# A different order for the first units of a single-core HGRN2 and Conformer layer on Trainium2

## The chip, the cores and the metric

The kernel runs on one core of one Trainium2 chip. The metric is device time in microseconds for one execution. A core has a matrix engine (PE, TensorE), a vector engine (DVE), a scalar engine (ACT, ScalarE), a general engine (POOL, GpSimd), and SP, which here only issues transfers. Each runs its own list of instructions in order and waits on semaphores for the others.

## The reference

One layer with a 512 x 2048 input, all in float32:

```python
h = rmsnorm(x, pre_norm_g)
proj = h @ w_in                                  # 2048 x 7168
q, fz, iv, gate_a, u, ug, gate_b = split(proj)
o_a = hgrn2_mixer(q, fz, iv, ...) * silu(gate_a) # 8 heads; iv are the values
o_b = conformer_conv(u, ug, ...) * silu(gate_b)  # a = u * sigmoid(ug), causal
                                                 # depthwise convolution of width 31,
                                                 # LayerNorm, swish
y = concatenate([o_a, o_b]) @ w_out
x = x + rmsnorm(y, post_norm_g)
```

## The kernel before

**Precision.** Every float32 product is made of three matmuls of rounded parts: high by high, high by low, low by high. ScalarE rounds a block of weights (`w_hi`, one copy of 128x1024), GpSimd subtracts that from the raw block (`w_lo`), and TensorE multiplies.

**Units.** The input projection is a list of units of 128x1024 weights. Units 0 to 3 are the gate columns (`UG`) and value columns (`U`) of the first channel tile of the convolution, two halves each; TensorE takes them in two passes over the tokens, with the transposes of `x` between. The list `UNITS` then goes on with the other seven channel tiles j. A conv unit (`UG` or `U`, j, half) is 24 matmuls of 128x512. Between the conv units stand value units (`V`), 12 matmuls each: they compute the values `iv` of all heads by a Strassen-like scheme of seven block products P1, P2, P5, P7, P6, P3, P4 of four units each. Before the change the list runs, from unit 4 on: UG half 0, P1 unit 0, UG half 1, P1 unit 1, U half 0, P1 unit 2, U half 1, P1 unit 3, all with j = 1, then j = 2 from unit 12 with the units of P2, and so on up to `N_HEAD` = 60. The heads and the output projection follow.

**What orders a unit n.** Its raw weights are loaded by SP (`conv_load`), once the low part of the unit that had this raw buffer before is done. ScalarE's rounding (`hi_unit` or `v_hi_unit`) waits for the load and for TensorE to have finished unit n-3 (a ring of four). GpSimd's subtraction (`lo_unit`) waits for the rounding, and TensorE's products wait for the subtraction (`lo_done`). A `UG` unit with half 0 also waits until the gate of the tile before has been taken out of its bank (`ug_taken`). That takes a chain: ScalarE makes |g|, exp and ln (L663, L665, L667), VectorE combines them with the bank (L1206, gives `ug_taken`), and ScalarE takes an exp (L809). VectorE multiplies that with U (L1211), and does the 31 taps of the convolution (L1158, L1162), shared out over the following units by `share_taps`.

**Between the units.** ScalarE makes three copies of 128x2048 for the scheme's sums: `v_minus` (L736), `v_first` (L738) and `v_then` (L740); the rounding of unit 4 stands after the first, and after the third the small functions of the lower bounds (L743 to L746), for which VectorE does a few 128x8 steps between. GpSimd has, beside the subtractions, twelve `affine_select` steps for masks (two after each of six units, L545 and L547), a memset, the accumulating transfers of weights (`ADDS_AFTER`, L589) and of token sums (`S_ADDS_AFTER`, L568). The first sum transfer reads `v_minus` and adds to `v_then`, so it waits for `v_then`.

Of the kernel before, what the change touches and what calls it, by code (L numbers as in the profile page):

```python
# [27 lines left out]
def build_layer(nc, x, pre_norm_g, post_norm_g, w_in, lb_logits, hg_norm_g, dw_kernel, dw_bias,  # L28
                conv_ln_g, conv_ln_b, w_out, out):
    fp32, fp32r, i8 = mybir.dt.float32, mybir.dt.float32r, mybir.dt.int8  # L30
    ALU, ACT, AX = mybir.AluOpType, mybir.ActivationFunctionType, mybir.AxisListType
# [7 lines left out]
    J = W_B // P  # L39
    KT = D // P  # L40
# [3 lines left out]
    RING = 4  # L44
# [11 lines left out]
    UNITS = [("UG", 0, 0), ("UG", 0, 1), ("U", 0, 0), ("U", 0, 1)]  # L56
    for j in range(1, J):
        conv = [(name, j, half) for name in ("UG", "U") for half in range(2)]
        vals_now = [("V",) + step for step in V_STEPS[4 * (j - 1):4 * j]]
        UNITS += conv + vals_now if j == J - 1 else [unit for both in zip(conv, vals_now) for unit in both]  # L60
    N_HEAD = len(UNITS)
    UNIT_AT = {unit: n for n, unit in enumerate(UNITS)}

# [55 lines left out]
    def v_added_to(kind, u):  # L119
# [11 lines left out]
                    16: ("first", "early_low_hi", 32), 20: ("first", "early_low_lo", 48),  # L131
                    30: ("then", "late_high_hi", 64), 33: ("then", "late_high_lo", 80),
                    38: ("first", "early_high_hi", 64), 41: ("first", "early_high_lo", 80)}
    ADDS_AFTER = {RING: ("P5", KT // 4 - 1)}
    for u in range(KT // 4):
        ADDS_AFTER[UNIT_AT["V", "P5", u] + 1] = ("P6", u)
        ADDS_AFTER[UNIT_AT["V", "P6", u] + 2] = ("P4", u)
# [6 lines left out]
    def share_taps(j, first, counts):  # L144

        w = 0
        for s, k in enumerate(counts):
            TAPS_AT.setdefault(first + s, []).append((j, w, w + k))
            w += k

    for j in range(J):
        share_taps(j, UNIT_AT["U", j, 1] + 1, (5, 3, 6, 3, 6, 3, 5) if j == 0 else (1, 6, 3, 6, 2, 6, 2, 5)
                   if j < J - 2 else (2, 7, 7, 8, 7) if j == J - 2 else (2, 3, 3, 3))


# [22 lines left out]
    with ctx:  # L178
# [325 lines left out]
        def _(pool):  # L504
# [3 lines left out]
            def link(ins):  # L508

                count[0] += 1  # L510
                ins.then_inc(pool_c, 1)
                pool.wait_ge(pool_c, count[0])
# [14 lines left out]
            def mask_step(n, second):  # L527

                if n < 3:
                    w = mask[:, MID_AT[n]:MID_AT[n + 1]].rearrange("p (g w) -> p g w", g=GROUPS)
                    first, then = [[-GROUP, GROUPS], [0, MID_W[n]]], [[GROUP, GROUPS], [0, MID_W[n]]]
                    low, base = -RUN * n, RUN * (n + 1) - 1
                elif n < 5:
                    m, at = ((4, FOUR_MASK), (2, TWO_MASK))[n - 3]
                    w = mask[:, at:at + P // 2].rearrange("p (g m) -> p g m", m=m)
                    first, then = [[-2 * m, P // (2 * m)], [0, m]], [[2 * m, P // (2 * m)], [0, m]]
                    low, base = 0, m - 1
                else:  # L540
                    w = near_mask.rearrange("p (g m) -> p g m", m=2)
                    first, then = [[-2, P // 2], [0, 2]], [[2, P // 2], [1, 2]]
                    low, base = 0, 0
                if not second:
                    return g.affine_select(out=w, in_=w, pattern=first, compare_op=ALU.is_ge, fill=0.0, base=low,  # L545
                                           channel_multiplier=1)
                return g.affine_select(out=w, in_=w, pattern=then, compare_op=ALU.is_ge, fill=0.0, base=base,  # L547
                                       channel_multiplier=-1)
# [49 lines left out]
            for n in range(RING, N_HEAD):  # L598
                if n in V_RAW:
                    lo_unit(n, n % RING, V_RAW[n] % RING)  # L600
                else:
                    v_lo_unit(n, UNITS[n][2])
                if 4 <= n < 10:
                    link(mask_step(n - 4, False))
                    link(mask_step(n - 4, True))
                if n == 12:
                    g.memset(probs, 0.0).then_inc(masks_ready, 1)
                if n in ADDS_AFTER:
                    v_add_weights(*ADDS_AFTER[n])
                if UNITS[n][1:] in V_SIDE:  # L610
                    v_side_rest(*UNITS[n][1:])
                if n in S_ADDS_AFTER:
                    v_add_tokens(*S_ADDS_AFTER[n])
# [33 lines left out]
        def _(act):  # L647
            A = nc.scalar.activation
# [86 lines left out]
            act.wait_ge(x_lo, 2 * KT)  # L735
            A(v_minus, late_low_lo, ACT.Copy, scale=-1.0).then_inc(v_turned, 1)  # L736
            hi_unit(RING, 0, 1)
            A(v_first, late_low_hi, ACT.Copy, scale=-1.0).then_inc(v_turned, 1)  # L738
            act.wait_ge(par_t, 1)
            A(v_then, late_low_hi, ACT.Copy, scale=-1.0).then_inc(v_turned, 1)  # L740

            act.wait_ge(lb_v, 1)
            A(lbw[:, 0:H], lbw[:, 0:H], ACT.Exp).then_inc(lb_s, 1)  # L743
            act.wait_ge(lb_v, 5)
            A(lbp[:, 0:H], lbw[:, H:2 * H], ACT.Ln, scale=-1.0, bias=1.0).then_inc(lb_s, 1)
            A(lbw[:, 3 * H:4 * H], lbw[:, 2 * H:3 * H], ACT.Ln).then_inc(lb_s, 1)  # L746
# [33 lines left out]
            def v_keep(kind, row, col):  # L780
# [4 lines left out]
                for n in range(2):  # L785
                    A(v_block(row, col, n), by_head(bank(4 + n)), ACT.Copy).then_inc(v_kept, 1)

            for n in range(2, N_HEAD + 2):
                unit = UNITS[n] if n < N_HEAD else None
                if unit and unit[1:] in V_SIDE:  # L790
                    v_side_rounded(*unit[1:])
                if unit and unit[0] == "V":
                    v_hi_unit(n, *unit[1:])
                elif n > RING and unit:
                    r = V_RAW[n]
                    hi_unit(n, n % RING, r // RING, raw=r % RING)
                elif not unit:
                    hi_unit(n, n % RING, (n - NO_RAW) // RING)
                s = n - 2
                before = UNITS[s - 1] if s else None  # L800
                if before and before[0] == "UG" and before[2] == 1:
                    j = before[1]
                    act.wait_ge(unit_done, s)
                    if j:
                        act.wait_ge(u_taken, j)
                    softplus_of_abs(bank(0), glu, ug_s, 3 * j)
                if s >= 2 and UNITS[s - 2][0] == "UG" and UNITS[s - 2][2] == 1:
                    act.wait_ge(ug_taken, UNITS[s - 2][1] + 1)
                    A(glu, glu, ACT.Exp).then_inc(glu_ready, 1)  # L809
                if before == ("V", "P1", 3):  # L810
                    v_keep("P1", 0, 0)
                    v_keep("P1", 1, 0)
                v_turn(s)
                if s >= 2 and UNITS[s - 2][0] == "UG" and UNITS[s - 2][2] == 1:
                    j, r = UNITS[s - 2][1], UNITS[s - 2][1] % 2
                    if j >= 2:
                        act.wait_ge(tap_done, TAPS * (j - 1))
                        A(mix[:, (H + j - 2) * T:(H + j - 1) * T], bank(2 + r), ACT.Copy).then_inc(y_kept, 1)
                    A(tap[:, r * (TAPS + 1):(r + 1) * (TAPS + 1)], par3[:, 0:TAPS + 1, j], ACT.Copy).then_inc(tap_ready, 1)
# [1088 lines left out]
```

## Time and profile before

| | us |
|---|---|
| median of 3 runs (863.19 to 864.01) | 864.01 |
| the profiled execution's own time | 860.58 |
| its span, first to last instruction | 858.9 |
| TensorE busy in the span | 844.8 |
| VectorE, ScalarE, GpSimd busy | 643.2, 446.7, 402.7 |

The profile is of one execution. Busy times are sums over a span in which the engines work side by side; what sets the end is read from who waits for whom.

### The profile page before, as it was taken

How to read it: one execution, taken by the hardware profiler on the slowest of the kernel's cores; microseconds unless marked ns; L12 is line 12 of the kernel's file. 1: busy time of each engine (PE TensorE's matmuls, PEld its weight loads, DVE VectorE, ACT ScalarE, POOL GpSimd, SP SyncE). 2: the span in 40 equal slices, each digit the busy share in tenths (PEclk: the TensorE clock that was granted, in tenths of full speed). 3: DMA queues.
4: the chain of work that ended last, by engine and by line, in shares of the span. 5: the costliest groups of instructions: out<-in, count | busy, mean ns of one | idle time of the engine just before them, and what ended most of it. 6: DMA issues, size and time to landing. Idle time of an engine off the chain costs nothing.

```text
span 858.9 us, 12144 instructions
## 1 busy us (share of the span) xinstructions
PE 844.8 (98%) x4162; PEld 708.8 (83%) x4162; DVE 643.2 (75%) x1033; ACT 446.7 (52%) x692; POOL 402.7 (47%) x209
## 2 busy tenths in 40 slices
PE   8999999999999999999999999999999999999996
PEld 7978888888888888888888888888888888888885
DVE  5569779998989994957758486684947893787557
ACT  7853444453432357646647564574656842554442
POOL 3688778799747345242533425244242444032000
PEclk9999999999999999999999999999999999999999
DMA  9989876879405224141331324223231257888945
GB/s 310 257 213 244 224 156 155 196 172 214 123 26 146 80 69 123 50 123 50 98 98 49 98 64 117 63 79 92 62 109 49 77 163 201 225 144 173 270 195 196
DMA packets 127135, 119.15 MB, mean 139 GB/s; under 512 B 3408, under 2 KB 102009, under 8 KB 124537
## 3 DMA queue, kind: packets, MB, share of 16 engines
q1 hardware_dynamic: 117289, 88.24, 33.7%
q0 software_dynamic: 9056, 25.17, 15.9%
q10 hardware_dynamic: 752, 5.25, 1.6%
q8 instruction: 22, 0.36, 0.2%
q14 instruction: 16, 0.13, 0.0%
HBM read 103.96 MB, written 4.19 MB: 126 GB/s over the span
## 4 chain that ended last, share of the span: by engine, by line
PE 95%; ACT 2%; DVE 1%; DMA 1%; issue 0%; DVEq 0%; SPq 0%; ACTq 0%
PE banks L1700 20%; PE banks L1702 19%; PE banks L1701 19%; PE banks L1733 6%; PE banks L1732 6%; PE banks L1734 6%; PE banks L1843 3%; PE banks L1844 3%; PE banks L1845 3%; PE banks L1643 1%; PE banks L1764 1%; PE banks L1754 1%; PE banks L1770 1%; PE banks L1798 1%; PE banks L1773 1%; DVE h_lo L1095 1%
## 5 line engine op out<-in xcount | busy, mean ns | idle before, releaser
L525 POOL TENSOR_TENSOR w_lo<-w_raw,w_hi 128x1024 fp32r<-128x1024 f32 x122 | 309.1, 2541 | 320.7 <-ACT w_hi L659 300.6
L1700 PE MATMUL banks<-h_hi,w_hi 128*128 128x512 f32 x736 | 291.2, 396 | 2.1 <-DVE work L1206 2.1
L1702 PE MATMUL banks<-h_hi,w_lo 128*128 128x512 f32 x736 | 286.7, 390 | 0.0
L1701 PE MATMUL banks<-h_lo,w_hi 128*128 128x512 f32 x736 | 286.5, 389 | 0.0
L1162 DVE SCALAR_TENSOR_TENSOR banks<-work,tap,banks 128x512 f32<-128x512 f32 x238 | 179.8, 755 | 7.9
L1700 PEld LDWEIGHTS banks<-h_hi,w_hi 128*128 128x128 f32 x736 | 138.3, 188 | 30.4 <-DVE work L1206 2.3
L1702 PEld LDWEIGHTS banks<-h_hi,w_lo 128*128 128x128 f32 x736 | 138.1, 188 | 29.2
L659 ACT ACTIVATE w_hi<-w_raw 128x1024 fp32r<-128x1024 f32 x104 | 109.4, 1052 | 100.7 <-PE banks L1702 57.5
L1701 PEld LDWEIGHTS banks<-h_lo,w_hi 128*128 128x128 f32 x736 | 138.3, 188 | 28.0 <-issue 0.5
L1843 PE MATMUL banks<-w_hi,h_hi 128*128 128x512 f32 x128 | 50.8, 397 | 0.0
L1845 PE MATMUL banks<-w_hi,h_lo 128*128 128x512 f32 x128 | 49.9, 390 | 0.0
L1844 PE MATMUL banks<-w_lo,h_hi 128*128 128x512 f32 x128 | 49.8, 389 | 0.0
L1732 PE MATMUL banks<-w_hi,sides 128*128 128x512 f32 x128 | 49.8, 389 | 0.0
L1733 PE MATMUL banks<-w_lo,sides 128*128 128x512 f32 x128 | 49.8, 389 | 0.0
L1734 PE MATMUL banks<-w_hi,sides 128*128 128x512 f32 x128 | 49.8, 389 | 0.0
L1000 ACT ACTIVATE w_hi<-w_raw 128x1024 fp32r<-128x1024 f32 x24 | 25.1, 1056 | 34.5 <-PE banks L1845 21.1
L1513 DVE TENSOR_TENSOR w_lo<-w_raw,w_hi 128x1024 fp32r<-128x1024 f32 x22 | 26.8, 1223 | 20.3 <-ACT w_hi L1000 20.3
L555 POOL TENSOR_TENSOR w_lo<-gates,w_hi 128x1024 fp32r<-128x1024 f32 x12 | 31.5, 2624 | 12.7 <-ACT w_hi L759 12.7
L1732 PE MATMUL banks<-w_hi,h_hi 128*128 128x512 f32 x96 | 37.3, 389 | 0.0
L1733 PE MATMUL banks<-w_lo,h_hi 128*128 128x512 f32 x96 | 37.3, 389 | 0.0
L1734 PE MATMUL banks<-w_hi,h_lo 128*128 128x512 f32 x96 | 37.3, 389 | 0.0
L1393 DVE COPY_PREDICATED work<-mask,banks 128x192 f32<-128x192 int8 (+2 forms) x48 | 14.6, 304 | 27.6 <-PE banks L1764 20.2
(232 smaller groups left out, 1302.1 us busy)
## 6 DMA issues: line engine op xcount, KB each, us to landing
w_raw<-in_w_in SPq DMA_DIRECT2D x112, 512.0 KB, 3.7
w_raw<-in_w_out SPq DMA_DIRECT2D x32, 512.0 KB, 5.3
gates<-in_w_in POOLq DMA_DIRECT2D x12, 512.0 KB, 8.1
work<-in_w_out POOLq DMA_DIRECT2D x12, 512.0 KB, 10.2
work<-h_hi POOLq DMA_DIRECT2D x4, 1024.0 KB, 9.9
work<-h_lo POOLq DMA_DIRECT2D x4, 1024.0 KB, 10.3
mix<-in_x ACTq DMA_DIRECT2D x4, 1024.0 KB, 10.6
out_y<-mix SPq DMA_DIRECT2D x3, 1024.0 KB, 3.9
```

Source lines behind the costliest of these rows:

```text
L525: g.tensor_tensor(w_lo[:, a], w_raw[:, r * UW:(r + 1) * UW], w_hi[:, a].bitcast(fp32), ALU.subtract).then_inc(lo_done, 1)
L659: A(w_hi[:, a], w_raw[:, raw * UW:(raw + 1) * UW], ACT.Copy).then_inc(hi_done, 1)
L1162: V.scalar_tensor_tensor(dst, src, tp[:, w:w + 1], acc, ALU.mult, ALU.add).then_inc(tap_done, 1)
L1700: mm(o, wh, hh, start=kt == 0, stop=False)
L1701: mm(o, wh, hl, start=False, stop=False)
L1702: ins = mm(o, wl, hh, start=False, stop=kt == KT - 1)
L1732: mm(bank(b + n), ah, w_hi[:, w], start=first, stop=False)
L1733: mm(bank(b + n), ah, w_lo[:, w], start=False, stop=False)
L1734: ins = mm(bank(b + n), al, w_hi[:, w], start=False, stop=last)
L1843: mm(o, ah, w_hi[:, w], start=first and k == 0, stop=False)
L1844: mm(o, ah, w_lo[:, w], start=False, stop=False)
L1845: ins = mm(o, al, w_hi[:, w], start=False, stop=last and k == 1)
```

## The change

Units 4 to 11 change places in pairs: the P1 unit of each pair now stands ahead of the conv unit. Nothing is added or removed. ScalarE rounds unit 5 ahead of the loop, and the third copy `v_then` moves from ahead of the first gate's chain to behind its last exp; the small functions of the lower bounds move ahead of the second copy. On GpSimd the mask steps begin two units later, the memset one unit later, and the last of the four P5 weight additions one unit later. The taps of the first two tiles are shared out anew, with the same totals of 31.

```diff
         vals_now = [("V",) + step for step in V_STEPS[4 * (j - 1):4 * j]]
-        UNITS += conv + vals_now if j == J - 1 else [unit for both in zip(conv, vals_now) for unit in both]
+        first, then = (vals_now, conv) if j == 1 else (conv, vals_now)
+        UNITS += conv + vals_now if j == J - 1 else [unit for both in zip(first, then) for unit in both]
...
-    ADDS_AFTER = {RING: ("P5", KT // 4 - 1)}
+    ADDS_AFTER = {RING + 1: ("P5", KT // 4 - 1)}
...
-        share_taps(j, UNIT_AT["U", j, 1] + 1, (5, 3, 6, 3, 6, 3, 5) if j == 0 else (1, 6, 3, 6, 2, 6, 2, 5)
+        share_taps(j, UNIT_AT["U", j, 1] + 1, (2, 6, 3, 6, 3, 6, 2, 3) if j == 0
+                   else (5, 2, 6, 3, 6, 3, 6) if j == 1 else (1, 6, 3, 6, 2, 6, 2, 5)
                    if j < J - 2 else (2, 7, 7, 8, 7) if j == J - 2 else (2, 3, 3, 3))
...
-                if 4 <= n < 10:
-                    link(mask_step(n - 4, False))
-                    link(mask_step(n - 4, True))
-                if n == 12:
+                if 6 <= n < 12:
+                    link(mask_step(n - 6, False))
+                    link(mask_step(n - 6, True))
+                if n == 13:
                     g.memset(probs, 0.0).then_inc(masks_ready, 1)
...
             A(v_minus, late_low_lo, ACT.Copy, scale=-1.0).then_inc(v_turned, 1)
             hi_unit(RING, 0, 1)
-            A(v_first, late_low_hi, ACT.Copy, scale=-1.0).then_inc(v_turned, 1)
-            act.wait_ge(par_t, 1)
-            A(v_then, late_low_hi, ACT.Copy, scale=-1.0).then_inc(v_turned, 1)
-
             act.wait_ge(lb_v, 1)
             A(lbw[:, 0:H], lbw[:, 0:H], ACT.Exp).then_inc(lb_s, 1)
+            A(v_first, late_low_hi, ACT.Copy, scale=-1.0).then_inc(v_turned, 1)
             act.wait_ge(lb_v, 5)
...
+            hi_unit(RING + 1, 1, 1)
+
             for n in range(2, N_HEAD + 2):
-                unit = UNITS[n] if n < N_HEAD else None
+                unit = UNITS[n] if n < N_HEAD and n not in (RING, RING + 1) else None
...
-                elif n > RING and unit:
+                elif n >= RING and unit:
...
-                elif not unit:
+                elif n >= N_HEAD:
...
                     A(glu, glu, ACT.Exp).then_inc(glu_ready, 1)
+                if s == 3:
+                    act.wait_ge(par_t, 1)
+                    A(v_then, late_low_hi, ACT.Copy, scale=-1.0).then_inc(v_turned, 1)
```

## Rows read from the trace of the kernel before

**Rows 1.** The page: engine busy time; and the clock of the core.
```profile
PE 844.8 (98%) x4162; PEld 708.8 (83%) x4162; DVE 643.2 (75%) x1033; ACT 446.7 (52%) x692; POOL 402.7 (47%) x209
...
core 0: 858.9 us, clock 0.998
```

**Rows 2.** Waits of PE: who waited for whom, us in total, times, longest.
```profile
PE banks L1700 <- DVE work L1206: 2.1, 1, 2.1
```

**Rows 3.** Timeline of PE: start, duration, instruction, [idle before, releaser].
```profile
41.95 1.12 PE L1643 MATMUL banks<-h_lo,w_hi 128*128 128x256 f32 x8
42.91 1.12 PE L1643 MATMUL banks<-h_hi,w_lo 128*128 128x256 f32 x8
46.12 0.50 PE L1700 MATMUL banks<-h_hi,w_hi 128*128 128x512 f32 x1 [2.10 <-DVE work L1206]
...
51.70 0.39 PE L1732 MATMUL banks<-w_hi,h_hi 128*128 128x512 f32 x1
...
54.42 0.39 PE L1700 MATMUL banks<-h_hi,w_hi 128*128 128x512 f32 x1
...
59.86 0.39 PE L1732 MATMUL banks<-w_hi,h_hi 128*128 128x512 f32 x1
```

**Rows 4.** Timeline of ACT over the same stretch.
```profile
37.50 1.04 ACT L659 ACTIVATE w_hi<-w_raw 128x1024 fp32r<-128x1024 f32 x1
38.45 1.90 ACT L738 ACTIVATE work<-h_hi 128x2048 f32<-128x2048 f32 x1
...
42.06 0.19 ACT L743 ACTIVATE lbw<-lbw 128x8 f32<-128x8 f32 x1
43.23 0.21 ACT L745 ACTIVATE lbp<-lbw 128x8 f32<-128x8 f32 x1 [0.99 <-DVE lbw L1142]
...
43.45 0.58 ACT L663 ACTIVATE work<-banks 128x512 f32<-128x512 f32 x1
...
45.25 1.04 ACT L759 ACTIVATE w_hi<-w_raw 128x1024 fp32r<-128x1024 f32 x1
46.20 0.61 ACT L809 ACTIVATE work<-work 128x512 f32<-128x512 f32 x1
...
46.87 1.05 ACT L659 ACTIVATE w_hi<-w_raw 128x1024 fp32r<-128x1024 f32 x1
```

**Rows 5.** Timeline of POOL over the same stretch.
```profile
38.63 2.41 POOL L525 TENSOR_TENSOR w_lo<-w_raw,w_hi 128x1024 fp32r<-128x1024 f32 x1 [3.10 <-ACT w_hi L659]
41.01 0.30 POOL L545 TENSOR_SCALAR_AFFINE_SELECT mask<-mask 128x96 int8<-128x96 int8 x1
...
49.41 2.39 POOL L525 TENSOR_TENSOR w_lo<-w_raw,w_hi 128x1024 fp32r<-128x1024 f32 x1
51.75 0.23 POOL L545 TENSOR_SCALAR_AFFINE_SELECT mask<-mask 128x32 int8<-128x32 int8 x1
...
53.21 2.72 POOL L525 TENSOR_TENSOR w_lo<-w_raw,w_hi 128x1024 fp32r<-128x1024 f32 x1
```

**Rows 6.** Timeline of DVE: its first step for the lower bounds, and the gate.
```profile
38.61 0.17 DVE L1133 TENSOR_TENSOR lbw<-par 128x8 f32<-128x8 f32 x1
...
45.38 0.69 DVE L1206 SCALAR_TENSOR_TENSOR work<-banks,work 128x512 f32<-128x512 f32 x1 [1.43 <-ACT work L667]
```

**Rows 7.** One issue of L401, the load of unit 7: start, and time to landing.
```profile
L401 SPq DMA_DIRECT2D w_raw<-in_w_in x1: 367/367/367, 27.6 to 27.6; - x1
...
DMA to landing us min/median/max: 10.0/10.0/10.0
```

**Rows 8.** Timeline in the P7 stretch: DVE, POOL, PE.
```profile
127.30 0.69 DVE L1206 SCALAR_TENSOR_TENSOR work<-banks,work 128x512 f32<-128x512 f32 x1 [2.45 <-ACT work L667]
...
169.40 1.30 POOL L574 TENSOR_TENSOR sides<-work,sides 128x512 fp32r<-128x512 f32 x1
...
174.10 0.39 PE L1732 MATMUL banks<-w_hi,sides 128*128 128x512 f32 x1
```

**Rows 9.** Timeline of POOL at the first head: two subtractions in one row.
```profile
306.25 7.37 POOL L525 TENSOR_TENSOR w_lo<-w_raw,w_hi 128x1024 fp32r<-128x1024 f32 x2 [7.47 <-ACT w_hi L659]
```

## The prediction, made before the changed kernel was run

> **What bounds the kernel now.** I read the page's busy times first: TensorE has work for 844.8 us of a span of 858.9 us, and its granted clock is 0.998 of full speed [rows 1]. No other engine is near that. So the kernel is bound by TensorE, and a change of order, which adds no matmul, can only win from the 14.1 us in which TensorE stands still. The waits of TensorE come next [rows 2]: the longest is one wait of 2.1 us for the gate that VectorE takes out of the bank. The list's other entries all lie ahead of it, at the start, and what else is idle is the tail behind the last matmul.
>
> The timeline of TensorE shows the place [rows 3]. The last two blocks of eight 128x256 matmuls of unit 3 start at 41.95 and 42.91, 0.96 apart, so the next unit could start at 43.87. Unit 4, a gate unit, starts at 46.12, released by VectorE. In this timeline the starts are what I count with, since a matmul's printed duration reaches over its successor. Unit lengths by starts: value unit 51.70 to 54.42, 2.72; conv unit 54.42 to 59.86, 5.44. Unit 4 took 46.12 to 51.70, 5.58, about 0.1 more than a conv unit, which is the slower start after the wait. So the place costs 46.12 - 43.87 + 0.11 = 2.36 us. That is the most that the change can win.
>
> Why the gate is late is in the timeline of ScalarE [rows 4]. The third 128x2048 copy and the small functions with their VectorE steps stand ahead of the gate's first function at 43.45, although its bank was complete with unit 1, two units of three such blocks ahead of 43.87, so by about 38. Its three functions take until 45.35 (three steps of 0.6 to 0.7), VectorE combines at 45.38 for 0.69 [rows 6], and TensorE follows at 46.12.
>
> **The change, part by part.**
>
> *Value unit ahead.* Unit 4 is now P1 unit 0. It needs no gate, only its low part. The rounding at 37.50 and the subtraction at 38.63 to 41.04 stay where they are [rows 4, 5]; only the loaded columns are others, and they come in longer rows. So TensorE goes on at 43.87. In place of the wait stands work that was due anyway. Unit 5 (gate) may start at 43.87 + 2.72 = 46.59, unit 6 (value) at 52.03, unit 7 (gate) at 54.75, unit 8 at 60.19, unit 9 at 62.9.
>
> *ScalarE's new order.* Worked out with start-to-start steps of [rows 4]: 0.95 for a rounding, 1.81 for a 2048 copy, about 0.1 for a small function.
> - Rounding of unit 4 at 37.50. The small exp needs VectorE's step that ends at 38.78 [rows 6], so it starts at 38.8; this wait is 0.3 of an idle engine.
> - `v_first` at 38.93, the two logarithms at 40.73 and 40.85. VectorE's steps between exp and logarithm took 43.23 - 42.06 = 1.17 and now lie under the copy.
> - Rounding of unit 5 at 40.95 to 42.0. Its load had been issued ahead of the one of unit 7, which went out at 27.6 and took 10.0 [rows 7].
> - The gate's functions 41.90 to 43.80, VectorE's combination 43.83 to 44.52, where it was 46.07. TensorE asks for it at 46.59: 2.1 us to spare. Even with the old time, 46.07, it would be in time.
> - The gate's last exp at 44.55, `v_then` at 45.07, the tap copy at 46.88, rounding of unit 6 at 47.03 to 48.08, of unit 7 at 47.98. It is here that `v_then` costs something: its 1.81 us now stand ahead of unit 6's rounding. The taps get their factors about when they did (their copy ended at 46.97, now 47.1).
>
> *GpSimd's queue.* The subtraction of unit 5 starts at 42.08 and ends at 44.49, due at 46.59. Then the weight addition of P5 unit 3 is issued, about 1.3 us, over before 46. Unit 6 at 48.17 to 50.56, due at 52.03: 1.5 to spare. Behind it stand the first mask pair and the first sum transfer, then unit 7. Before, the same row of steps took 53.21 - 49.41 = 3.80 from the one subtraction to the next, with a mask pair that was smaller (0.23 against 0.30 for the first step) [rows 5]; I take 3.95. So unit 7's subtraction starts at 52.12, takes 2.72 as the one behind the earlier transfer did, and ends at 54.84; TensorE can follow at about 54.9 and wants to at 54.75. **Here 0.15 us goes back.** Unit 8: one mask pair of 0.6 and 2.4, done at 57.9, due at 60.3. Unit 9: mask pair and transfer 1.4, then 2.7, done at 62.0, due at 63.0. Unit 10 is done at 65.5, due at 68.5. Unit 11, behind mask pairs and a transfer that I count at 1.7, is done at 69.9, due at 71.2. So unit 9 with 1.0 and unit 11 with 1.3 are the next tightest. The mask steps and the memset are wanted first in the heads, hundreds of us later; the P5 addition at unit 27. They cost nothing.
>
> *SP's queue.* The loads wait for low parts; those come at 44.5 instead of 48.8, at 50.6 instead of 51.8, at 54.8 instead of 55.9 for units 5, 6, 7, so every later load leaves earlier. Unit 7's load is now a conv load. With the old landing at 37.6 [rows 7] and its rounding at 47.98 it has 10 us to spare, so even twice the transfer time is covered.
>
> *VectorE.* The taps begin about 0.3 us earlier and are the same in number. What matters is whether VectorE keeps up with a TensorE that is 2.2 us ahead of its old time. At 127.30 VectorE has been idle for 2.45 [rows 8]. Even if it had not moved at all until then, it would still be in time there, by 0.25. From there on everything waits in the same relations as before. The tightest of those is in the P7 stretch: GpSimd ends the rest of a sum at 170.70 and TensorE uses it at 174.10, 3.4 to spare [rows 8].
>
> **The sum.** -2.36 (the wait and its slow start) + 0.15 (unit 7) = -2.2 us. The profiled execution would go from a span of 858.9 to 856.7, its own time from 860.58 to 858.4. The median of the runs lies 3.4 above the profiled execution's time; nothing in the change touches what makes that up, so I carry the difference over: 864.0 - 2.2 = **861.8 us**. Bounds: nothing lost at unit 7 gives 861.65; the runs themselves scatter by 0.8.
>
> **A rule weighed.** GpSimd's subtraction is what the margin at unit 7 hangs on. It takes 2.39 at 49.41, with VectorE's taps running beside it [rows 5], but 7.37 for two at 306.25 [rows 9], 3.69 each. The Trainium skill, SBUF — State Buffer, section "Who interferes with whom", says why that can be: a VectorE instruction with two inputs in SBUF and a GpSimd instruction that reads SBUF exclude each other for a whole instruction. The taps read one operand from a bank, so by this rule too the low price holds here; were it the high one, the next part's second rival would be the result.
>
> **The rivals.**
> - *The wait moves to unit 7 (no change that can be measured).* The margin there is -0.15 on a chain of ten steps. If each of `v_then`, the mask pair, the transfer's issue and two subtractions is 0.1 to 0.4 longer than I took, unit 7 is 0.6 to 2.1 late, and the time is 862.3 to 864.0. For it: the queue ahead is dense. Against it: every step has a row in the same stretch. From 0.63 us late on, the gain is under the 0.2% (1.7 us) that a measurement of this kernel can tell from none. I give it, with smaller losses elsewhere, 0.29.
> - *GpSimd's subtractions slow down (slower than before).* At 3.69 in place of 2.4 to 2.7, the six subtractions of units 6 to 11 each lose 1.1, together 6.6, less the 1.3 to spare at unit 11: 5.3, net 864.0 - 2.4 + 5.3 = about 867. The sign turns, by more than 1.7 us, from 0.9 us a subtraction on. Against it is the 2.39 row beside the same taps. 0.07.
> - *VectorE falls behind in the P7 stretch (slower or same).* It would have to be later by 3.4 + 2.2 for the gain to be gone; the idle 2.45 at 127.30 speaks against that. 0.03, about 864 to 866.
> - *The exchange doesn't do what it says*: TensorE waits for the gate at unit 5 just as it did at unit 4. The old gate time 46.07 is already ahead of 46.59, so this needs the gate to be later than before. 0.01.
>
> **How the numbers follow.** The forecast has 0.60. Its own range is 861.2 to 862.3, for the scatter of a median and a loss at unit 7 of up to 0.6. With the first rival, and its upper end at no change, 861.0 to 864.3 holds about 0.85. Faster by over 0.2% is 0.60, within 0.2% is 0.30, slower 0.10 (second rival, most of the third).
>
> **What the profile of the changed kernel would show.** Right: the entry of 2.1 us for VectorE's gate is gone from the waits of TensorE; the first 12 matmuls of 128x512 start at 43.9; VectorE's gate row at about 43.8; `v_then` at 45.1; GpSimd's subtraction of unit 7 ends near 54.8, and TensorE waits there for 0 to 0.4; the first gate unit of the third tile, which started at 78.9 (59.86 and three value and two conv units behind it), starts at 76.7. The span is 856.7. Wrong: a wait of TensorE on GpSimd between 52 and 72 of over 0.6, a subtraction over 3 us, or a TensorE wait behind 100 that was not there before.

## The result, and the profile after

The changed kernel takes 859.83 us (median of 8 runs, 859.29 to 861.14); the kernel before takes 862.60 in the 8 runs beside it (862.39 to 864.01), three of which are those of the table ahead; the five others lie at 862.39 to 862.60. The ratio is 0.9971, with a 95% interval of 0.9962 to 0.9980: faster by 0.29%, or 2.8 us. The forecast was faster by 2.2 us, and 861.8 us with a range from 861.0. The time came out below the forecast's range, although the sign and the place were right. Two numbers carry the miss. The gain is 2.8 in place of 2.2; and the kernel before stands at 862.4 to 862.8 in the medians of its longer sets of runs (11 to 21), 1.2 to 1.6 under the 864.01 that the forecast was taken from.

The page of the changed kernel, to be held against [rows 1]. Its profiled execution took 859.81 us.

```profile
PE 845.8 (99%) x4162; PEld 709.7 (83%) x4162; DVE 644.8 (75%) x1033; ACT 446.9 (52%) x692; POOL 402.7 (47%) x209
...
core 0: 858.1 us, clock 0.997
```

The span is 858.1 and not 856.7. VectorE is busy 1.6 us longer with the same 1033 instructions; that will matter. The waits of TensorE, to be held against [rows 2]:

```profile
PE banks L1704 <- POOL w_lo L527: 0.7, 1, 0.7
```

The wait of 2.1 for VectorE's gate is gone, and a wait of 0.7 for GpSimd's low part has come. The timeline of TensorE shows where, beside [rows 3] (lines have moved down by 2 to 4: L1700 is now L1704, L1732 is L1736):

```profile
43.52 1.12 PE L1647 MATMUL banks<-h_hi,w_lo 128*128 128x256 f32 x8
44.48 0.40 PE L1736 MATMUL banks<-w_hi,h_hi 128*128 128x512 f32 x1
...
47.23 0.39 PE L1704 MATMUL banks<-h_hi,w_hi 128*128 128x512 f32 x1
...
52.67 0.39 PE L1736 MATMUL banks<-w_hi,h_hi 128*128 128x512 f32 x1
...
56.27 0.50 PE L1704 MATMUL banks<-h_hi,w_hi 128*128 128x512 f32 x1 [0.73 <-POOL w_lo L527]
...
78.17 0.39 PE L1704 MATMUL banks<-h_hi,w_hi 128*128 128x512 f32 x1
```

Unit 4, now the value unit, follows the last block of unit 3 by 0.96, without a gap: 44.48. All of this execution runs 0.61 later than the forecast's 43.87, because its start did (below); so I read intervals and not times. Units 4 to 6 take 2.75, 5.44 and 2.72. Unit 7 was due at 52.67 + 2.72 = 55.39 and starts at 56.27. With the slower start behind a wait, 0.11 as in the prediction, that is 0.99 us lost where 0.15 was forecast.

The timelines of VectorE, GpSimd and ScalarE show why GpSimd was late with unit 7:

```profile
39.90 1.79 DVE L1141 TENSOR_TENSOR lbw<-lbw 128x8 f32<-128x8 f32 x1
41.72 0.17 DVE L1143 TENSOR_TENSOR lbw<-lbw 128x8 f32<-128x8 f32 x1
...
45.23 0.69 DVE L1210 SCALAR_TENSOR_TENSOR work<-banks,work 128x512 f32<-128x512 f32 x1 [2.38 <-ACT work L669]
```
```profile
39.25 2.41 POOL L527 TENSOR_TENSOR w_lo<-w_raw,w_hi 128x1024 fp32r<-128x1024 f32 x1 [3.00 <-ACT w_hi L661]
...
49.58 2.41 POOL L527 TENSOR_TENSOR w_lo<-w_raw,w_hi 128x1024 fp32r<-128x1024 f32 x1 [2.56 <-ACT w_hi L758]
...
53.52 2.70 POOL L527 TENSOR_TENSOR w_lo<-w_raw,w_hi 128x1024 fp32r<-128x1024 f32 x1
```
```profile
42.13 0.21 ACT L744 ACTIVATE lbp<-lbw 128x8 f32<-128x8 f32 x1 [0.70 <-DVE lbw L1146]
...
46.49 1.90 ACT L813 ACTIVATE work<-h_hi 128x2048 f32<-128x2048 f32 x1
...
48.45 1.05 ACT L758 ACTIVATE w_hi<-w_raw 128x1024 fp32r<-128x1024 f32 x1
```

VectorE multiplies 128x8 elements in 1.79 us; its neighbour of the same shape takes 0.17. The multiplication ends at 41.69, GpSimd's subtraction of unit 4, which had begun ahead of it, at 41.66. ScalarE stands for 0.70 behind it, and everything that was counted on from there is late: VectorE's gate (45.23, forecast 43.83 + 0.61 = 44.44), `v_then` (46.49 against 45.68), the rounding of unit 6, its subtraction (49.58 against 48.78), and unit 7's subtraction, which ends at 56.22 where 55.45 was to be had. In the kernel before, the same multiplication stood at 42.52, where GpSimd ran no subtraction but issued a transfer, and took 0.17. VectorE and GpSimd there:

```profile
42.52 0.17 DVE L1137 TENSOR_TENSOR lbw<-lbw 128x8 f32<-128x8 f32 x1
```
```profile
42.01 1.25 POOL L589 DMA_DIRECT2D gates<-in_w_in  x1 [0.36 <-POOL mask L547]
```

The change brought the exp forward, and so put VectorE's steps under the subtraction.

### The profile page after: what moved, and what is told of

The parts are those of the page before. It is cut to its first block, busy times and chain, and to the rows that moved or that the text cites. A ratio compares the mean times of both kernels' runs of the same rounds, so it can differ in the third digit from the quotient of the medians.

```text
span 858.1 us, 12144 instructions
## 1 busy us (share of the span) xinstructions
PE 845.8 (99%) x4162; PEld 709.7 (83%) x4162; DVE 644.8 (75%) x1033; ACT 446.9 (52%) x692; POOL 402.7 (47%) x209
## 4 chain that ended last, share of the span: by engine, by line
PE 96%; ACT 1%; DVE 1%; POOL 1%; issue 0%; DVEq 0%; POOLq 0%; ACTq 0%
PE banks L1704 19%; PE banks L1706 19%; PE banks L1705 19%; PE banks L1737 6%; PE banks L1738 6%; PE banks L1736 6%; PE banks L1849 3%; PE banks L1848 3%; PE banks L1847 3%; PE banks L1647 2%; PE banks L1768 1%; PE banks L1758 1%; PE banks L1616 1%; PE banks L1774 1%; PE banks L1802 1%; PE banks L1777 1%
## 5 line engine op out<-in xcount | busy, mean ns | idle before, releaser
L1704 PE MATMUL banks<-h_hi,w_hi 128*128 128x512 f32 x736 | 291.2, 396 | 0.7 <-POOL w_lo L527 0.7
L1704 PEld LDWEIGHTS banks<-h_hi,w_hi 128*128 128x128 f32 x736 | 138.3, 188 | 29.2 <-POOL w_lo L527 1.1
L1736 PE MATMUL banks<-w_hi,sides 128*128 128x512 f32 x128 | 49.8, 389 | 0.0
L1736 PE MATMUL banks<-w_hi,h_hi 128*128 128x512 f32 x96 | 37.4, 389 | 0.0
```

Source lines behind the costliest of these rows:

```text
L1704: mm(o, wh, hh, start=kt == 0, stop=False)
L1736: mm(bank(b + n), ah, w_hi[:, w], start=first, stop=False)
```

## The experiments

Theory A, after this result: the gain is that of the removed wait, less what the late chain to unit 7 costs, and this lateness comes from the one held-up step of VectorE. Rival B: the gain comes from the new order of units, and unit 7 is late because GpSimd's queue is dense. Rival C: the first profile of before isn't what most executions look like, and the gain has a part that no row of it shows.

**The kernel before once more** (no edit).

> The kernel before, unchanged, profiled and timed once more. Theory A (the profiled execution of before, 860.58, was a quick one only because its start was quick): the wait for the gate at unit 4 is again 2.1 us, the first matmul of 128x512 starts later than 46.12 in the measure in which the start is slower, by up to 2 us, and the mean granted clock is below 0.998. Theory B (the wait at unit 4 is usually longer than in the first profile, which would explain why the medians differ by 2.8 us where the place could give 2.4): a wait of 3 to 4 us there. Ratio to before 1.000 by both.

Measured: 862.83 us (11 runs) against 862.44 (21 runs), ratio 1.0000 (0.9991 to 1.0009). Its profiled execution took 862.77, span 861.0, mean clock 0.995. The wait is there again, and behind it stands what the first profile did not have. The timeline of TensorE:

```profile
46.68 0.50 PE L1700 MATMUL banks<-h_hi,w_hi 128*128 128x512 f32 x1 [2.13 <-DVE work L1206]
...
47.50 0.50 PE L1700 MATMUL banks<-h_hi,w_hi 128*128 128x512 f32 x1
47.79 0.63 PE L1701 MATMUL banks<-h_lo,w_hi 128*128 128x512 f32 x1
48.21 0.63 PE L1702 MATMUL banks<-h_hi,w_lo 128*128 128x512 f32 x1
...
50.77 0.53 PE L1702 MATMUL banks<-h_hi,w_lo 128*128 128x512 f32 x1
51.14 0.40 PE L1700 MATMUL banks<-h_hi,w_hi 128*128 128x512 f32 x1
...
53.90 0.39 PE L1732 MATMUL banks<-w_hi,h_hi 128*128 128x512 f32 x1
```

The matmuls from 47.79 to 50.77 start 0.43 apart, those behind them 0.23. The windows of the same stretch (stretch, length, busy time and instructions of each engine, granted clock, DMA share, GB/s):

```profile
46.00:48.00 2.00, 1.32 (x5) 1.07 (x6) 1.22 (x2) 2.00 (x4) 1.06 (x1) 0.91 1.08 198
48.00:50.00 2.00, 2.00 (x6) 1.54 (x6) 1.89 (x4) 1.42 (x2) 1.85 (x4) 0.50 0.10 19
50.00:52.00 2.00, 2.00 (x8) 1.65 (x7) 1.93 (x3) 0.00 (x0) 2.00 (x1) 0.74 0.67 166
```

The middle one of these windows in the first profile:

```profile
48.00:50.00 2.00, 2.00 (x11) 1.65 (x10) 1.90 (x3) 0.86 (x1) 1.85 (x4) 1.00 0.11 12
```

From 48 to 50 the granted clock is 0.50, the lower of its two levels (1.2 and 2.4 GHz), after TensorE had stood idle for 2.13 and had then begun again. Unit 4 takes 53.90 - 46.68 = 7.22 here and took 5.58 in the first profile, where the clock is 1.00 in every one of these windows. So the stretch costs 1.64 us. The other 0.56 of the later start comes from the beginning: the warm-up's matmuls (40 rows) took 7.09 here and 6.14 in the first profile (7.19 in the profile of the changed kernel). Of the 32 runs of before in this comparison 29 have a mean clock of 0.994 to 0.996, as this one has, and take 861.91 to 863.82; three have 0.997 or 0.998 and take 860.54 to 861.62. The first profile, 860.58 at 0.998, is one of that rare kind. That the 29 all had the stretch at half the clock is read from their mean clocks; one of them was profiled. Rival C holds.

**The units' part alone**: the unit order, GpSimd's queue and the taps of after, with ScalarE's order of before.

```diff
+        first, then = (vals_now, conv) if j == 1 else (conv, vals_now)
+        UNITS += conv + vals_now if j == J - 1 else [unit for both in zip(first, then) for unit in both]
...
+    ADDS_AFTER = {RING + 1: ("P5", KT // 4 - 1)}
...
+                if 6 <= n < 12:
...
+                unit = UNITS[n] if n < N_HEAD and n != RING else None
```

> One part alone: the new order of units, with its GpSimd queue and taps, but ScalarE's order of before (second and third copy ahead of the small functions and of the gate, unit 5 rounded in the loop behind the gate's three functions). Theory A (it is ScalarE's order that gives the gain): unit 5's rounding stays at 45.25 and its subtraction ends at 48.8, where TensorE wants it at 46.6; a wait of 2.2 us on GpSimd in place of the one on VectorE, ratio to before 1.000 (0.999 to 1.001). Theory B (the value unit that fills the wait gives the gain by itself): ratio 0.997, no wait over 0.5 us.

Measured: 861.97 us (860.89 to 862.29, 11 runs), ratio 0.9991 (0.9982 to 1.0000). The wait has moved by one unit and kept its length, in TensorE's waits:

```profile
PE banks L1702 <- POOL w_lo L527: 2.0, 1, 2.0
```

Unit 5 waits at 49.30, for the low part of a rounding that ScalarE reaches only at 45.66, behind the copies and the gate. The value unit ahead by itself wins next to nothing. The runs fall into two groups: five at 860.89 to 861.23, all with a mean clock of 0.997 or 0.998, and six at 861.97 to 862.29, all with 0.995. The profiled execution is of the first group, and its granted clock behind the wait is 1.00; no trace shows one of the second.

**ScalarE's part alone**: the unit order of before; the exp ahead of `v_first`, and `v_then` behind the gate's last exp.

```diff
-            A(v_first, late_low_hi, ACT.Copy, scale=-1.0).then_inc(v_turned, 1)
-            act.wait_ge(par_t, 1)
-            A(v_then, late_low_hi, ACT.Copy, scale=-1.0).then_inc(v_turned, 1)
-
             act.wait_ge(lb_v, 1)
             A(lbw[:, 0:H], lbw[:, 0:H], ACT.Exp).then_inc(lb_s, 1)
+            A(v_first, late_low_hi, ACT.Copy, scale=-1.0).then_inc(v_turned, 1)
...
+                if s == 3:
+                    act.wait_ge(par_t, 1)
+                    A(v_then, late_low_hi, ACT.Copy, scale=-1.0).then_inc(v_turned, 1)
```

> The other part alone: the order of units of before, with ScalarE's second copy behind the small exp and its third copy behind the gate's last exp. Theory A: the gate is ready at 44.4 where TensorE wants it at 43.9 (in the measure of the first profile), so the wait of 2.1 falls to about 0.5, no other wait comes, and the ratio to before is 0.998 (0.9975 to 0.9985 by the profile's 1.7 us), the same as the whole change within 0.0005. Theory B (the value unit ahead is needed): the wait stays above 1.5 us and the ratio is 0.9995 or more.

Measured: 859.59 us (859.16 to 859.95, 5 runs), ratio 0.9965 (0.9952 to 0.9979), as fast as the whole change. The wait came out as expected and the ratio did not: 0.9975 to 0.9985 left out the clock behind the old wait. TensorE waits 0.42 at unit 4 and nowhere behind it. In VectorE's timeline the multiplication is held up here too, and again ends 0.03 after GpSimd's subtraction, which ended at 38.91 + 2.43 = 41.34:

```profile
39.57 1.80 DVE L1137 TENSOR_TENSOR lbw<-lbw 128x8 f32<-128x8 f32 x1
```

So the gain is in ScalarE's order, and rival B falls.

**Small steps with one operand in the state buffer** (SBUF, the core's memory for tiles), on the changed kernel: the reciprocal goes into a free part of a bank (of the memory that TensorE writes its sums to), the multiplication reads it there, and x - x is made as x times 0, which has the same value here.

```diff
-            V.reciprocal(lbw[:, H:2 * H], lbw[:, 0:H]).then_inc(lb_v, 1)
+            V.reciprocal(bank(2)[:, 384:384 + H], lbw[:, 0:H]).then_inc(lb_v, 1)
...
-            V.tensor_tensor(lbw[:, 0:H], lbw[:, 0:H], lbw[:, H:2 * H], ALU.mult).then_inc(lb_v, 1)
+            V.tensor_tensor(lbw[:, 0:H], lbw[:, 0:H], bank(2)[:, 384:384 + H], ALU.mult).then_inc(lb_v, 1)
...
-            V.tensor_tensor(lbw[:, H:2 * H], lbw[:, 0:H], lbw[:, 0:H], ALU.subtract).then_inc(lb_v, 1)
+            V.tensor_scalar(lbw[:, H:2 * H], lbw[:, 0:H], 0.0, None, ALU.mult).then_inc(lb_v, 1)
```

> The changed kernel, with VectorE's small steps of 128x8 between the exp and the logarithms each reading at most one operand from SBUF: the reciprocal goes to an unused part of a bank, and x - x is made as x times 0. Theory A (the multiplication of two SBUF operands was held up by GpSimd's subtraction of unit 4, 1.79 us where it took 0.17, and made the whole chain up to unit 7 late by 0.8): the step takes about 0.2 us, ScalarE's logarithm follows the second copy without a wait, the wait at unit 7 falls from 0.73 to at most 0.1, and the ratio to the changed kernel's is better by 0.0009 (to before about 0.996 to 0.9965). Theory B (the step was late for another reason): it still takes over 1 us, and nothing changes.

Measured: 859.54 us (5 runs), ratio 0.9964 (0.9950 to 0.9978), wait 0.52 at unit 7. The expectation of at most 0.1 missed. VectorE's timeline:

```profile
39.45 0.16 DVE L1141 TENSOR_TENSOR lbw<-lbw,banks 128x8 f32<-128x8 f32 x1
39.65 1.59 DVE L1143 TENSOR_SCALAR lbw<-lbw 128x8 f32<-128x8 f32 x1
```

The multiplication is free of the hold-up; the next step, with one operand but from state buffer to state buffer, has it instead, until 41.24 (the subtraction: 38.79 + 2.42 = 41.21). One small step of 0.2 fewer is left behind the hold-up, which is what the wait became shorter by.

**The rounding of unit 5 ahead of the two logarithms**, on the changed kernel, so that ScalarE does useful work while VectorE is held.

```diff
             A(v_first, late_low_hi, ACT.Copy, scale=-1.0).then_inc(v_turned, 1)
+            hi_unit(RING + 1, 1, 1)
             act.wait_ge(lb_v, 5)
...
-            hi_unit(RING + 1, 1, 1)
```

> The changed kernel, with the rounding of unit 5 ahead of the two logarithms instead of behind them. VectorE's small multiplication is still held up by GpSimd's subtraction of unit 4 (about 1.8 us), but ScalarE has a rounding of 0.95 to do meanwhile. Theory A (that hold-up is what made unit 7 late by more than forecast): ScalarE waits no longer for VectorE, everything behind moves up by 0.7, the wait at unit 7 falls from 0.73 to about 0.1, the time is 0.7 to 0.8 us below the changed kernel's, ratio to before 0.9960 to 0.9965. Theory B (the late part lies elsewhere in ScalarE's or GpSimd's queue): wait at unit 7 stays at 0.5 or more.

Measured: 859.50 us (858.94 to 860.96, 6 runs), ratio 0.9968 (0.9956 to 0.9980), wait 0.48 at unit 7: another miss. ScalarE no longer waits behind `v_first`, but unit 5's subtraction now starts at 41.97, and a later small step runs into that one. VectorE's timeline:

```profile
42.12 2.28 DVE L1147 TENSOR_SCALAR lbp<-lbw 128x8 f32<-128x8 f32 x1 [0.50 <-ACT lbw L746]
44.43 0.17 DVE L1149 TENSOR_TENSOR lbp<-lbp 128x8 f32<-128x8 f32 x1
44.52 0.68 DVE L1209 SCALAR_TENSOR_TENSOR work<-banks,work 128x512 f32<-128x512 f32 x1
```

The gate row stands right behind it.

**All three small results in a bank**, on the changed kernel, and the maximum and ScalarE's first logarithm read there.

```diff
+            spare = bank(2)[:, 384:384 + 3 * H]
+            V.reciprocal(spare[:, 0:H], lbw[:, 0:H]).then_inc(lb_v, 1)
...
+            V.tensor_tensor(spare[:, H:2 * H], lbw[:, 0:H], spare[:, 0:H], ALU.mult).then_inc(lb_v, 1)
...
+            V.tensor_scalar(spare[:, 2 * H:3 * H], spare[:, H:2 * H], 0.0, None, ALU.mult).then_inc(lb_v, 1)
...
+            V.tensor_scalar(lbw[:, 2 * H:3 * H], spare[:, 2 * H:3 * H], LB_FLOOR, 2.0 ** 50, ALU.max, ALU.mult).then_inc(lb_v, 1)
```

> The changed kernel, with all three of VectorE's small results between exp and logarithm in an unused part of a bank, so that no step of the chain writes SBUF from SBUF or reads two operands from it while GpSimd subtracts. Theory A (GpSimd's subtraction holds up any such step, which cost 0.8 us at unit 7): each step takes 0.2 us, ScalarE does not wait behind the second copy, the wait at unit 7 is at most 0.15 instead of 0.73, and the time is 0.8 to 1.3 us below the changed kernel's on the same chip. Theory B (the steps are late for another reason): one of them still takes over 1 us.

Measured: 858.85 us (858.51 to 859.36, 5 runs), ratio 0.9958 (0.9944 to 0.9971). VectorE's timeline, all of it beside GpSimd's subtraction of 39.04 to 41.46:

```profile
39.46 0.21 DVE L1140 RECIPROCAL banks<-lbw 128x8 f32<-128x8 f32 x1 [0.28 <-ACT lbw L741]
39.70 0.17 DVE L1142 TENSOR_TENSOR banks<-lbw,banks 128x8 f32<-128x8 f32 x1
39.91 0.17 DVE L1144 TENSOR_SCALAR banks<-banks 128x8 f32<-128x8 f32 x1
40.12 0.17 DVE L1147 TENSOR_SCALAR lbw<-banks 128x8 f32<-128x8 f32 x1
```

No hold-up; ScalarE goes on from `v_first` without a wait; `v_then` at 45.45; unit 7's subtraction from 52.47 to 55.20, and TensorE has no wait on it in the list. That is the prediction's chain as it was worked out, and its value: 859.67 for the changed kernel on the same chip less 858.85 is 0.8 (859.18 to 860.22 against 858.51 to 859.36).

**The changed kernel once more** (no edit).

> The changed kernel once more, on the same chip as the two others. Theory A: wait at unit 7 of 0.6 to 0.8 again, VectorE's multiplication again held up until GpSimd's subtraction ends (about 1.8 us), median 859.5 to 860.0, ratio 0.9965 to 0.9975; executions about 1.3 us longer at a lower mean clock come in a minority. Theory B (the first profile of it was an exception): wait under 0.3.

Measured: 859.67 us (859.18 to 860.22, 6 runs), ratio 0.9967 (0.9955 to 0.9980); wait 0.73 at unit 7, the multiplication 1.80, as in the first profile.

**Masks elsewhere**: on the changed kernel, GpSimd's mask pairs stand behind units 4, 5 and 8 to 11 in place of 6 to 11, so none stands ahead of unit 7.

```diff
-                if 6 <= n < 12:
-                    link(mask_step(n - 6, False))
-                    link(mask_step(n - 6, True))
+                if n in (4, 5, 8, 9, 10, 11):
+                    step = (4, 5, 8, 9, 10, 11).index(n)
+                    link(mask_step(step, False))
+                    link(mask_step(step, True))
```

> The changed kernel, with no mask pair between the subtractions of units 6 and 7: the pairs stand behind units 4, 5, 8, 9, 10, 11. Theory A (unit 7 is late by what stands in GpSimd's queue between the two subtractions): 0.6 to 0.7 of that goes, the wait at unit 7 falls from 0.73 to about 0.1, with VectorE's hold-up unchanged; ratio to before 0.9960 to 0.9965. Theory B: unit 7 waits for its load or rounding, and the wait stays.

Measured: 858.52 us (858.12 to 858.99, 5 runs), ratio 0.9952 (0.9938 to 0.9966), span 856.8, no wait of TensorE behind the start; a wait of 0.1 and 0.9960 to 0.9965 had been expected. VectorE's multiplication still takes 1.80; the lateness is there and its end is covered. So the wait at unit 7 needs both, the held-up step and the mask pair behind unit 6. The prediction had counted the pair; it had not counted the held-up step. GpSimd's timeline, where the pair between 49.58 and 53.52 of the changed kernel is missing:

```profile
49.20 2.40 POOL L527 TENSOR_TENSOR w_lo<-w_raw,w_hi 128x1024 fp32r<-128x1024 f32 x1 [1.52 <-ACT w_hi L759]
51.56 0.89 POOL L570 DMA_DIRECT2D work<-mix  x1
52.18 5.06 POOL L527 TENSOR_TENSOR w_lo<-w_raw,w_hi 128x1024 fp32r<-128x1024 f32 x2
```

**The gate ahead of the logarithms**, with the unit order of before: the gate's functions directly behind `v_first`, then the two logarithms; VectorE's last two small steps behind its gate.

```diff
-            act.wait_ge(lb_v, 5)
-            A(lbp[:, 0:H], lbw[:, H:2 * H], ACT.Ln, scale=-1.0, bias=1.0).then_inc(lb_s, 1)
-            A(lbw[:, 3 * H:4 * H], lbw[:, 2 * H:3 * H], ACT.Ln).then_inc(lb_s, 1)
...
                     softplus_of_abs(bank(0), glu, ug_s, 3 * j)
+                    if j == 0:
+                        act.wait_ge(lb_v, 5)
+                        A(lbp[:, 0:H], lbw[:, H:2 * H], ACT.Ln, scale=-1.0, bias=1.0).then_inc(lb_s, 1)
+                        A(lbw[:, 3 * H:4 * H], lbw[:, 2 * H:3 * H], ACT.Ln).then_inc(lb_s, 1)
...
+                if s == 3:
+                    act.wait_ge(par_t, 1)
+                    A(v_then, late_low_hi, ACT.Copy, scale=-1.0).then_inc(v_turned, 1)
```

> The kernel before in its own order of units, with the gate's three functions directly behind the second copy: the third copy stands behind the gate's last exp, and the two logarithms (with VectorE's last two steps for them) behind the gate's functions. Theory A: the gate is ready at 43.3 in the measure of the first profile, ahead of 43.9, TensorE does not wait between unit 3 and unit 60, and it is the fastest version: 0.5 us below the one with the gate's order alone (859.6) and 0.3 to 1.0 below the changed kernel, about 859.0, ratio 0.9955 to 0.9962. Theory B (the value unit ahead is needed to cover the place): a wait of over 0.5 us at unit 4 or 5.

Measured: 858.53 us (858.07 to 859.21, 5 runs), ratio 0.9952 (0.9938 to 0.9965). VectorE's gate row is at 43.58, and TensorE has no wait behind the start. The wait can be removed with ScalarE's order and two small steps of VectorE, no unit moved. This kernel and the one with the masks have the lowest medians of the case; the interval of each still touches that of the changed kernel, and they are not told apart from the kernel with its small results in a bank (858.85).

**The wait filled with useless matmuls**, on the kernel before: ahead of unit 4 TensorE multiplies the identity into a spare bank, first by a call for 16, later for 8. The results aren't read.

```diff
                 name, j, half = UNITS[n]
+                if n == RING:
+                    keep_warm(16)
```

> The kernel before, with 16 matmuls of 128x128 that nobody reads (into a part of a bank that is free there) ahead of unit 4, so that TensorE works on through most of the wait for the gate. The wait itself stays: unit 4 starts no earlier. Theory A (in most executions of before the idle 2.1 us is followed by a stretch at half the clock, as in the second profile of it, where nine matmuls from 47.79 on stand 0.43 apart instead of 0.23): that stretch is gone, the time falls by 1.3 to 1.6 us to about 861.0 and the ratio to before is 0.9983 to 0.9987. Theory B (the stretch at half the clock has nothing to do with the idle time): ratio 1.000.

> The kernel before, with 8 unread matmuls of 128x128 ahead of unit 4 in place of the 16 of the run named filled, which at 0.117 us for each half took 3.7 us and so made unit 4 start 1.5 us late. Eight take 1.9 of the 2.2 us between unit 3 and the gate. Theory A (idle 2.1 us is followed by a stretch at half the clock in most executions of before, at 1.4 us): unit 4 starts when it did, 2.8 us behind unit 3's last block, no matmul behind it is slower than 0.25 from start to start, the time is 1.0 to 1.6 us below before, ratio 0.9982 to 0.9988. Theory B (no connection): ratio 1.000.

Measured: with 16, 862.27 us (11 runs) against 862.62, ratio 0.9998 (0.9989 to 1.0007). The 16 stand as 32 rows and took 3.73 us, so unit 4 began at 48.21, 1.2 later than its gate, out of the bank at 46.96, would have let it; the clock stayed up (0.997 or 0.998 in all 11), and what that gave back was paid for in filling. The expected 861.0 missed, since the edit was mis-sized. With 8, 860.87 us (11 runs) against 862.39 (16 runs), ratio 0.9983 (0.9974 to 0.9992); ten of the 11 have a mean clock of 0.997 or 0.998, and one, 862.09, has 0.995. Its timeline of TensorE, and two of its windows:

```profile
44.55 1.95 PE L1612 MATMUL banks<-ident 128*128 128x128 f32 x16
46.82 0.50 PE L1700 MATMUL banks<-h_hi,w_hi 128*128 128x512 f32 x1 [0.33 <-DVE work L1206]
47.16 0.39 PE L1701 MATMUL banks<-h_lo,w_hi 128*128 128x512 f32 x1
```
```profile
48.00:50.00 2.00, 2.00 (x11) 1.63 (x10) 1.89 (x4) 1.56 (x2) 1.93 (x3) 1.00 0.16 33
50.00:52.00 2.00, 2.00 (x11) 1.65 (x10) 1.93 (x3) 0.00 (x0) 1.92 (x2) 1.00 0.60 151
```

Unit 4 starts no earlier than in the kernel before (3.24 behind the start of unit 3's last block, against 3.25), since it waits for the same gate, and 2 us of useless work have been added; yet the kernel is 1.5 us faster. The granted clock is 1.00 where it was 0.50. That is the price of the stretch, measured by itself, and it agrees with the 1.64 from the unit's length (unit 4 takes 5.59 here).

## Why the prediction was wrong

*What bounds the kernel, and the place.* Right. The 2.1 us at unit 4 were the only wait to win, and they are won.

*The value of the place, 2.36.* Right for the execution in which it was read, and too small for most others. The step that failed reads: "the median of the runs lies 3.4 above the profiled execution's time; nothing in the change touches what makes that up, so I carry the difference over". The change does touch it. In 29 of 32 executions, by their mean clock, the stretch at half clock follows the wait, 1.5 to 1.6 us, and goes with it. Of the rest of the 3.4, 0.56 is the first profile's quicker start, and about 1.2 is a median of three that lay high: 864.01, where later sets of 11 to 21 runs gave 862.39 to 862.83. Why those three lay high isn't shown. A small slip beside it: by its own rows unit 4's slower start is 5.58 - 5.44 = 0.14, not 0.11.

*Value unit ahead.* As forecast: no gap behind unit 3, and value unit 4 takes 2.75. But it was not what won: without ScalarE's new order the wait only goes on to unit 5, and with that order alone the gain is there.

*ScalarE's order.* The steps up to the exp are right to 0.1 when the 0.61 of the start is taken off. The step that failed reads: "VectorE's steps between exp and logarithm took 43.23 - 42.06 = 1.17 and now lie under the copy". Beside GpSimd's subtraction they take 2.4 (39.66 to 42.09), more than the copy covers, and ScalarE waits for 0.70. The price of a moved step was taken from a place where GpSimd ran no subtraction.

*GpSimd's queue.* The intervals are right: 2.41 for a subtraction, 3.94 from unit 6's to unit 7's (forecast 3.95), 2.70 for the latter. Its start was late by what ScalarE had lost. So the term "0.15" at unit 7 measured 0.99: 0.88 of a later start, and 0.11 for the slower start behind a wait, which the prediction counted at unit 4 and left out here. The wait of 0.73 at 56.27 is over the 0.6 that the prediction named as a sign of being wrong. The kernel with its small results in a bank, which takes the hold-up alone away, gives 0.8 of that back. Behind unit 7 nothing waits, as forecast; GpSimd's low parts for units 8 to 11 were in time.

*VectorE and the P7 stretch, SP's queue.* Right; the list of TensorE's waits has no other entry than the one at unit 7 and those at the start. The first gate unit of the third tile starts at 78.17 where 76.7 was forecast: 0.61 of that is the start, 0.84 the mis-sized term.

*The sum.* Measured by parts: -2.36 for the wait, about -1.5 for the clock behind it, +0.99 at unit 7, together about -2.9; the medians give -2.8. The profiles give the same without the scatter of the start. From the start of unit 3's last block to the end of the span the first profile of before took 858.9 - 42.91 = 816.0, its second 861.0 - 43.43 = 817.6, the changed kernel 858.1 - 43.52 = 814.6, and the kernel with its small results in a bank 857.1 - 43.32 = 813.8. From the first of these to the third it is -1.4 where the forecast had -2.2 (that is the late unit 7), and from the first to the second +1.6 (the clock).

*The rule that was weighed.* It was held against the subtraction beside the taps, and the row there agreed: 2.41. It bore on another pair. The Trainium skill, SBUF — State Buffer, section "Who interferes with whom", says that whichever of VectorE and GpSimd comes first keeps the shared ports for its whole instruction, that a VectorE instruction with both inputs in SBUF wants them against a GpSimd instruction that reads, and that `tensor_scalar` can want them by its two-port mode. The trace agrees: six multiplications with both inputs in the state buffer were held for 1.79 or 1.80 us, two `tensor_scalar` steps from state buffer to state buffer for 1.59 and 2.28; the reciprocal with its one input was not (0.20, in the same subtraction), nor were the steps with an operand or the result in a bank (0.16 to 0.21). That the small instruction is the one that loses, since it comes second, is the part that the prediction passed over. Not every row of GpSimd holds a step, though: with ScalarE's part alone an `affine_select` begins at 41.29 for 0.31 (roughly, since the subtraction ahead of it ends at 41.34), and VectorE's next step with both inputs in the state buffer, at 41.40, takes 0.18.

The prediction also misread the row that it weighed the rule with. The 7.37 for two subtractions is not 3.69 each. GpSimd's line over that stretch, and VectorE beside it:

```profile
L525 POOL TENSOR_TENSOR w_lo<-w_raw,w_hi x2: 2398/3702/5007, 306.2 to 311.2; 128x1024 fp32r<-128x1024 f32 x2
```
```profile
307.88 1.09 DVE L1358 TENSOR_TENSOR work<-work 128x384 f32<-128x384 f32 x3
308.88 4.87 DVE L1239 SCALAR_TENSOR_TENSOR mix<-banks,mix 128x512 f32<-128x512 f32 x8
```

The first takes 5.01 and the second 2.40. VectorE runs two-input steps from before 306.25 until 308.9, then steps with an operand in a bank, and 308.9 + 2.4 is 311.3, where the first ends. So it looks like the same hold-up the other way round, once and for 2.6; no run tests it.

*The rivals.* The first rival, the wait that moves to unit 7, is what happened in part: 0.99 lost, inside its 0.6 to 2.1. Its time was taken from the same false base. The others did not occur; GpSimd's subtractions there took 2.4 to 2.7.

*What stays open.* Two of the 8 runs of the changed kernel (861.02 and 861.14) have a mean clock of 0.995, the other six 0.997 or 0.998 and 859.29 to 860.32; the kernel with the rounding ahead of the logarithms has two such of six; the changed kernel once more, with the same wait of 0.73, has none of six. The kernels without a wait there (masks, gate first, results in a bank) have none in 15 runs, but neither have the two with waits of 0.42 and 0.52, in 10. It looks like the half-clock stretch behind the shorter wait, but no trace caught one. Nor is it shown why about one execution of before in ten escapes the stretch, or why five of 11 did with the wait of 2.0 at unit 5; in the one of before that was profiled the warm-up was 1 us shorter, but in that of the units' part alone it was 7.07.

## What to carry to other kernels

When a step is moved, ask what will run beside it in its new place: an instruction of 0.17 us can take 1.8 if another engine already holds what it needs, and the delay is that engine's whole remaining instruction, whatever the size of the small one. A wait of the bounding engine is worth more than its own length if the clock falls behind it; where one profile stands well under the median of the runs, take a second one before carrying the difference over. Ahead of a critical chain, look first for the cheapest order on the engine that feeds it: here ScalarE's order alone did all that the reordering of units was there for.

## What the runs showed of the hardware

- In the second profile of before TensorE stood idle for 2.13 us, with no other gap in its rows from 16.2 to 44.4, and began again at 46.68; the granted clock fell to 0.50 from about 47.8 to 51 (by the spacing of the matmuls; 0.50 in the window from 48 to 50) and matmuls of 128x512 started 0.43 apart in place of 0.23: 1.64 us. With 1.95 us of small matmuls in that gap, and 0.33 of waiting left, it stayed at 1.00.
- VectorE instructions on 128x8 elements, held by a GpSimd subtraction that had started first, ended 0.02 to 0.03 us after it in all eight cases; at 41.69, 41.37, 41.24 and 41.76, for example, behind 41.66, 41.34, 41.21 and 41.73.
- The same instructions with an operand or the result in a bank took 0.16 to 0.21 beside the same subtraction.
- The same warm-up (40 rows of 128x128) took 6.14 us in the first profile of before and 6.71 to 7.49 in the twelve others, in which TensorE came to the end of unit 3 0.1 to 0.9 later.
